# A decoder trunk on eight cores: bf16 copies of the sample states, made in HBM in the first pass over the layers

## What was changed

Stage `cw` gets a third kind, "st": in the first pass, in the u/z loop of layers 1 and 3, eight casting transfers (HBM to HBM, 2 MB of f32 read and 1 MB of bf16 written each) copy the sample states of layers 0 and 2, one at every even step and one after the loop. In the second pass `sb` reads the copy in bf16 where it read f32 with a cast.

```diff
     for k in range(2, 16):
+        if p == 0 and k % 2 == 0:
+            yield "cw", (i - 1, "st", k // 2 - 1)
         for st in together(uz(k), {0: sp(k - 2)[0:1], 1: sp(k - 2)[1:]}):
             yield st
...
         if k == 15:
             yield "w", (("wg", i, p, 1), 5)
+    if p == 0:
+        yield "cw", (i - 1, "st", 7)
     yield from sp(14)
...
+    st_b = nc.dram_tensor("st_b", [2, 8, 128, 16, 256], BF16).ap()
...
-        CW = {(i, k): sum(16 for a in of("cw") if a[:2] == (i, k)) for i in (0, 2) for k in ("wo", "wg")}
+        CW = {(i, k): sum(16 for a in of("cw") if a[:2] == (i, k)) for i in (0, 2) for k in ("wq", "wv", "wo", "wg", "st")}
...
                 elif kind == "wg":
                     out, src = WGb[j, n], WG[i, n]
+                else:
+                    out, src = st_b[j, n], st_in[j, n]
                 nc.gpsimd.dma_start(out=out.rearrange("p a c -> p (a c)"), in_=src.rearrange("p a c -> p (a c)")).then_inc(d_cw[i, kind], 16)
...
                 for k in range(2):
-                    nc.gpsimd.dma_start(out=snb[:, 8 * k:8 * k + 8, :], in_=st_in[i // 2, h, :, 8 * k:8 * k + 8, :]).then_inc(d_sn[k], 16)
+                    pool.wait_ge(d_cw[i, "st"], CW[i, "st"])
+                    nc.gpsimd.dma_start(out=snb[:, 8 * k:8 * k + 8, :], in_=st_b[i // 2, h, :, 8 * k:8 * k + 8, :]).then_inc(d_sn[k], 16)
```

## The program it belongs to

```python
def trunk(x, p, s_hgrn, ...):
    for i in range(DEPTH):
        j = i // N_MIXERS
        hn = rmsnorm(h, norm_mix[i])
        if i % N_MIXERS == 0:
            y, S = hgrn2_mixer(hn, s_hgrn[j], w_in_a[j], lbs[j], gnorm_a[j], w_out_a[j])
        else:
            y, vt = chunk_mlp_mixer(hn, w_in_b[j], ln_v_g[j], ln_v_b[j], w_spatial[j], b_spatial[j], w_out_b[j])
        h = h + y
        gate = jax.nn.sigmoid(rmsnorm(h, norm_ple[i]) @ w_ple_gate[i])
        h = h + gate * (p[i] @ w_ple_proj[i])
# in hgrn2_chunkwise, for every head; for a sample the chunk is one token:
        o_inter = jnp.einsum('bthk,bhkv->bthv', qb * jnp.exp(b), S)
        S = jnp.exp(b_last)[..., None] * S + jnp.einsum('bshk,bshv->bhkv', k_dec, vb)
```

## The kernel as it stood

| | before |
|---|---|
| timed runs, median (lowest to highest) | 3044.13 us (2880.2 to 3227.24), 3 runs |
| the profiled execution's own time | 2902.29 us |
| its span on the slowest core (all cores) | 2901.2 us (2864.1 to 2901.2) |
| busy: TensorE, VectorE, ScalarE, GpSimd | 91%, 60%, 46%, 22% |
| DMA queue of the casting transfers | 188.79 MB, 37.2% of 16 engines' span |
| state read of `snb`, per transfer | 512 KB landed, median 7.9 us |
| copies WOb<-WO in HBM, per transfer | 1024 KB written, median 12.2 us |
| WBUZ loads of layer 1, first pass, issued at | 515.38, 530.08, 544.79, 559.50, 574.21 us |

### Profiler output for the unedited kernel

How to read it: one execution, slowest core, us unless ns; L and a number is a source line. 1 busy time by engine, 2 the same in 40 slices (tenths; PEclk the granted TensorE clock), 3 DMA queues, 4 the chain that set the end, 5 groups by cost and what they waited for, 6 DMA issues and landing times.

```text
span 2901.2 us, 49097 instructions; the slowest of 8 cores (2864.1 to 2901.2 us)
## 1 busy us (share of the span) xinstructions
PE 2646.0 (91%) x15334; PEld 1304.6 (45%) x15616; DVE 1747.3 (60%) x2784; ACT 1347.3 (46%) x3159; POOL 648.2 (22%) x881
## 2 busy tenths in 40 slices
PE   4999799989899899988899999988989999989888
PEld 2445344444455444444344444444544444534444
DVE  3567344754777345755688844477458886446754
ACT  3556356324566355325455534622345554364223
POOL 1333210001343210012344422000124443200001
PEclk8789999999999999999899999998999999999999
DMA  5484433731374351734587743265047886054721
GB/s 116 72 125 79 75 58 59 128 70 28 72 135 79 75 94 29 143 84 138 130 196 197 192 130 67 50 133 110 1 99 187 196 204 209 1 102 85 123 58 45
DMA packets 61707, 302.93 MB, mean 104 GB/s; under 512 B 7056, under 2 KB 13456, under 8 KB 37520
## 3 DMA queue, kind: packets, MB, share of 16 engines
q0 software_dynamic: 31552, 188.79, 37.2%
q1 hardware_dynamic: 29904, 110.98, 10.9%
HBM read 427.38 MB, written 61.15 MB: 168 GB/s over the span
## 4 chain that ended last, share of the span: by engine, by line
PE 73%; DVE 10%; issue 6%; DMA 6%; ACT 4%; POOL 2%; DVEq 0%; SPq 0%; ACTq 0%; POOLq 0%
PE pR L807 13%; PE pR L910 12%; PE pR L996 12%; PE pR L984 8%; PE pR L779 8%; PE pR L934 7%; DMA w<-WG 2%; PE pTr L761 2%; PE pP L948 2%; PE pP L839 1%; DMA w<-WBV 1%; PE pR L897 1%; DVE C L1327 1%; DVE htok L1272 1%; PE pP L827 1%
## 5 line engine op out<-in xcount | busy, mean ns | idle before, releaser
L807 PE MATMUL pR<-w,hn 128*128 128x512 bf16 (+1 forms) x2096 | 526.1, 395 | 20.3 <-ACT hn L1050 7.7
L910 PE MATMUL pR<-w,gT 128*128 128x512 bf16 x1984 | 473.3, 389 | 27.2 <-DVE gT L1587 18.2
L996 PE MATMUL pR<-hn,w 128*128 128x512 bf16 x1994 | 459.5, 382 | 19.1 <-DVE C L1561 15.0
L1045 ACT ACTIVATE junk<-hx 128x1024 bf16<-128x1024 f32 x144 | 152.0, 1056 | 430.9 <-DVE hx L1459 272.0
L807 PEld LDWEIGHTS pR<-w,hn 128*128 128x128 bf16 (+1 forms) x2176 | 207.4, 100 | 267.7 <-issue 96.5
L1272 DVE SCALAR_TENSOR_TENSOR htok<-hx,rsn,C 128x1024 bf16<-128x1024 f32 x120 | 154.1, 1284 | 275.9 <-POOL rsn L1671 272.4
L910 PEld LDWEIGHTS pR<-w,gT 128*128 128x128 bf16 x2048 | 201.5, 100 | 263.6 <-issue 49.9
L996 PEld LDWEIGHTS pR<-hn,w 128*128 128x128 bf16 x2048 | 194.7, 98 | 237.2 <-issue 26.7
L779 PE MATMUL pR<-hn,w 128*128 128x512 bf16 x991 | 251.9, 402 | 9.9 <-ACT hn L1050 5.8
L934 PE MATMUL pR<-w,hn 128*128 128x512 bf16 x1001 | 235.1, 387 | 16.1 <-DMA w<-WG 13.3
L984 PE MATMUL pR<-w,hn 128*128 128x512 bf16 (+1 forms) x1062 | 243.7, 387 | 6.6 <-DMA w<-WBV 4.9
(11 more groups left out here) (202 smaller groups left out, 4193.5 us busy)
## 6 DMA issues: line engine op xcount, KB each, us to landing
w<-WAVZ POOLq DMA_DIRECT2D x32, 1024.0 KB, 11.8
w<-WBUZ POOLq DMA_DIRECT2D x32, 1024.0 KB, 10.3
w<-st_in SPq DMA_DIRECT2D x28, 1024.0 KB, 9.3
ss_out<-w SPq DMA_DIRECT2D x28, 1024.0 KB, 6.3
w<-WO POOLq DMA_DIRECT2D x24, 1024.0 KB, 14.7
w<-WAQF POOLq DMA_DIRECT2D x32, 512.0 KB, 6.2
w<-WBV POOLq DMA_DIRECT2D x16, 1024.0 KB, 14.5
snb<-st_in POOLq DMA_DIRECT2D x32, 512.0 KB, 7.9
```

The source lines that it names most:

```text
L807: ins = mm(pp[0:M, :], lhsT=hn[:, kt, lt * 128:lt * 128 + M], rhs=w[:, kt, :], start=(kt == 0), stop=(kt == 7))
L910: ins = mm(pp[:, :], lhsT=gT[:, a, 128 * lt:128 * lt + 128], rhs=w[:, a % 8, :], start=(a == 0), stop=(a == 15))
L996: ins = mm(pp[:, :], lhsT=w[:, kt, off:off + 128], rhs=hn[:, kt, 512 * b:512 * b + 512], start=(kt == 0), stop=(kt == 7))
L1045: fn(out=junk[:, :], in_=hx[:, lt, :], func=AF.Square, scale=1.0 / 32.0, accum_out=ssn[:, n % 16:n % 16 + 1]).then_inc(s_sq, 1)
```

## A guess before measuring

TensorE was taken to set the pace in the u/z loop, DMA engines next. About 20 us of waits in two layers, less a 0 to 3 us second-pass gain, gave about +20 us: 3065 us against 3044, range 2900 to 3150.

## Measured

The kernel now needs 2.8% more time.

The kernel with the change is slower: the ratio of its time to that of before is 1.0275, with a 95% interval of 1.0245 to 1.0305. Its median is 2962.6 us (2960.61 to 3152.92, 4 runs). Both kernels also have executions in which the cores of one die run at a lower clock and the time is some per cent longer, and the ratio leaves those out; they are why the median of before stands at 3044.13 us with three runs and at 2964.68 us with four.

What follows compares the result with a forecast made beforehand.

Steps and rivals of the forecast that it cites:

- The direction and the place: First pass, u/z loops of layers 1 and 3: WBUZ loads queue behind the copies and TensorE waits, 20 us together.
- about 5.7 us of all DMA engines: u/z loops of layers 1 and 3: each state copy, as large as a weight load, costs what one load alone costs.
- the 17.6 that were forecast: u/z loop: a period with three transfers needs 11.9 + 5.7 = 17.6 us of DMA where it has 14.7.
- The overload per period: u/z loop: DMA backlog of 2.9 us per period, about 12 us over four.
- 8 to 12 us of waiting in each loop: u/z loops of layers 1 and 3: TensorE waits some 8 to 12 us in each, 20 us together.
- The second pass gains nothing: Second pass: state reads halve in source bytes, but TensorE waits for no state there; gain about 0 to 3 us.
- The contrary case: Second pass: lighter DMA frees VectorE's state loads and stores, cutting waits on VectorE by some 30 us, to 3015 us.
- The further DMA issues on GpSimd: GpSimd: the 16 further issues lie on no path.

## Review

### Why the direction was right and the size too small

**What was forecast.** Slower by about 20 us (+0.7%), with 0.72 on a time within 2% and 0.24 on one slower by more than that. Measured was +2.75%, which is 79 us on 2883 us, and so the less likely outcome. The direction and the place were right; the sum was too small by a factor of four. The forecast level of 3065 us was built on the median of 3044 us, which a fourth run moved to 2965 us, so the step from before to after is what can be judged. That the measured 2963 us lies in the range of 2900 to 3150 is owed to the width of the range, which was set by the spread of the runs and not by the sum.

**The main cause.** The sixteen copies stand in the u/z loops of layers 1 and 3 in the first pass, ahead of the weight loads of those loops in the DMA engines. The engines can't do both in the time of the loop, so the WBUZ loads land late and TensorE waits. With the same copies issued in the output-projection stages, in layer 1 at a DMA share of 0.01 before, the ratio was 1.0006 and not 1.0275. With the copies made in the loop and never read, it was 1.0286. On core 1 the two loops grew by 38.2 and 37.6 us, 75.8 of the 84.3 us by which its span grew.

**The step that failed: "about 5.7 us of all DMA engines" for a copy.** That is what a weight load costs when it runs alone, and a copy spaced out in the output-projection stage of layer 1 takes 5.6 to 6.6 us. In the loop a copy adds 9.8 us. DMA share times time, from the first WBUZ load to 660 us, is 0.53 x 159.1 = 84 us before and 0.89 x 183.2 = 163 us after, and the difference is eight copies (9.4 to 10.2 us each over the eight cores):

```profile
500.90:660.00 159.10, 148.30 (x785) 71.84 (x800) 104.06 (x144) 47.42 (x77) 12.95 (x27) 0.97 0.53 97
```

```profile
476.80:660.00 183.20, 143.84 (x725) 67.02 (x724) 96.66 (x137) 41.68 (x69) 15.02 (x31) 0.89 0.89 130
```

Four such casts that landed in SBUF, one after the other, added 6.3 to 8.8 us each in the loop, 7.3 in the mean, and four copies in a burst away from the loop cost 7.2 to 8.0 us each. So the write to HBM and the crowding of the DMA engines may both raise the price, and how the surplus divides between them stays open. A period of the loop with a WBUZ load, a WO load and a copy then needs 11.9 + 9.8 = 21.7 us, not the 17.6 that were forecast, against 14.7 us that it has. The WBUZ loads were indeed issued 22.0 and 23.0 us apart (520.72, 542.73, 565.74 us) once the backlog had built up, and 19.6 to 23.4 us apart on the other cores. The overload per period is 7.0 us, not 2.9.

**Why this multiplies.** The forecast was 8 to 12 us of waiting in each loop, and layer 1 on the slowest core has 29.5 us more than before. The first periods hide a part of the backlog, because a load has two steps' time to land; what exceeds that comes out as waiting, and a period that is short by 7.0 us exceeds it early. TensorE's waits on WBUZ loads went from 0.6 to 57.9 us in eight waits on the slowest core; the longest of a core is 12.5 to 15.4 us.

**Where TensorE's time went, and the clock.** TensorE's granted clock was 1.00 throughout this loop before (2.4 GHz). After the waits it was 0.83, 0.84 and 0.92 in stretches of about 20 us, and 0.64 in the one where TensorE did nothing. The mean matmul of the loop went from 379 to 401 ns. In layer 1 on core 2 the loop grew by 38.1 us (103.5 to 141.6): 29.5 us more waiting for WBUZ, and 446 recorded matmuls x 22 ns = 10 us of slower matmuls. The forecast had no term for the second part. But this says how TensorE spent the time and not that a full clock would have given 10 us back. From the issue of the first WBUZ load to the landing of the last one, the windows of before and after are:

```profile
500.89:588.94 88.05, 87.22 (x469) 42.59 (x476) 66.99 (x98) 28.69 (x49) 6.65 (x13) 1.00 0.76 132
```

```profile
476.82:601.55 124.73, 94.82 (x478) 44.22 (x476) 69.69 (x102) 28.81 (x49) 10.80 (x20) 0.89 0.99 142
```

So 36.7 of the 38.1 us arise while the DMA engines are full, where faster matmuls would mostly have waited longer for the same load. What is left of the loop took 15.4 us before and 16.9 after. By this the clock costs about 1.5 us a loop as an estimate; no run tests it.

**What held.** The second pass gains nothing, as forecast (0 to 3 us). The state reads of `snb` do land sooner, with a median of 4.9 us against 7.9, but nothing waited for them: TensorE's waits there end with vectors and copies, and the few for a DMA (7.4 us, 1.7 before) are all for weight loads. The contrary case, a lighter second pass that would free VectorE's transfers and save 30 us, did not come: with the copies out of the way, the kernel with bf16 reads is equal to before within 0.2%. The further DMA issues on GpSimd took 0.5 us each, and no wait on them shows.

**What may lie under the 9.8 us.** In the stretch of before at a full DMA share (1.02), 165 GB/s landed as bf16, so 330 GB/s were read from HBM as f32. In the loop of after at a share of 0.99, 140 GB/s landed over 141.6 us, 19.8 MB; read were 39.6 MB, and about seven copies of 1.05 MB were written to HBM, together 47 MB or 331 GB/s. The two agree: what the loop is short of looks like HBM traffic, in which a copy counts 3.1 MB (9.5 us at 330 GB/s) and a load 2.1 MB (6.4 us), close to the measured 9.8 and somewhat under the 7.3 of a cast into SBUF. This is argued from rates and not shown by a run of its own, and the other placings speak against one fixed price by bytes. Away from the loop, four copies in a burst moved 12.6 MB in 29.5 us of busy engines, 427 GB/s, and a spaced copy moved its 3.1 MB in 5.6 us, about 560 GB/s.

The Trainium skill's page "HBM Reference", section "Specifications (TRN2)", gives about 358 GB/s per core while both cores of a pair stream, and says that a core streaming alone gets well more. The 330 and 331 GB/s here lie 8% under that figure and the 427 GB/s of the burst above it. The trace doesn't contradict the page and doesn't confirm it either, as which cores streamed at the same moment was not measured. By the page's figure a copy would be estimated at 8.8 us, less than the 9.8 measured in the loop and more than the 5.6 of a spaced copy.

### What to carry to other kernels

A transfer that nothing waits for still has to be placed. Put it in a stretch whose DMA share is near 0, not in one at 0.8, and count the work of a whole period, not the share of one slice. Do not price an HBM-to-HBM cast by a load of the same size that runs alone: that load took 5.7 us, and the cast added 9.8 in the full loop. The bytes that it reads and writes in HBM, half again those of the same cast into SBUF, gave a closer estimate for the full loop, 9.5 us. And before making a read cheaper, look for who waits for it: here nobody did, and the best placing of the change only breaks even.

### What the runs showed of the hardware that was not expected

The same copy of 2 MB f32 to 1 MB bf16 within HBM took 5.6 to 6.6 us of the 16 DMA engines when spaced, 7.2 to 8.0 us in a burst of four, and 9.4 to 10.2 us among weight loads, so a DMA share of 0.8 read before a change doesn't say how much more fits. And with 29.5 us of additional waits in the loop TensorE's granted clock fell from 1.00 to between 0.83 and 0.92 after the waits, and the mean matmul went from 379 to 401 ns. As the DMA engines were full meanwhile, little of that can have reached the kernel's time.
